# First stage of a hybrid Hyena/attention/MoE layer: modulation product in four 32-column array tiles, x read once, filter normaliser applied after the inverse transform

### What is the reference?

```python
mod = silu_c @ w_mod[l] + b_mod[l]            # w_mod: 1024 x 6144
mod_c = silu_cc @ w_mod[l] + b_mod[l]
sh1, sc1, g1, sh2, sc2, g2 = jnp.split(mod[:, None, :], 6, axis=-1)
csh1, csc1, cg1, csh2, csc2, cg2 = jnp.split(mod_c, 6)
hx = modulate(rms_norm(x, norm1_g[l]), sh1, sc1)
hc = modulate(rms_norm(ctx, norm1_g[l]), csh1, csc1)
# q, k, v from hx and hc; attention
...
kern = jnp.concatenate([h_fwd, jnp.zeros((1, HYENA_WIDTH), F32), h_bwd[1:][::-1]], axis=0)
return kern / jnp.sum(jnp.abs(kern), axis=0, keepdims=True)
...
u = (v * x1).astype(F32)
U = jnp.fft.rfft(u, n=2 * L, axis=1)
K = jnp.fft.rfft(kern, axis=0)
y = jnp.fft.irfft(U * K[None], n=2 * L, axis=1)[:, :L]
y = (y + u * bias.astype(F32)) * x2.astype(F32)
# output projection and gated residual; then 16 experts (w_gate, w_up, w_down) and a second gated residual
```

### Which lines change?

1. w_mod comes in units of 512 rows x 512 columns, two for each of 12 column blocks. The eight row chunks of 128 of a block are spread over four column groups of the array: chunk j and chunk 4+j add up in PSUM partitions 32j to 32j+31, of which only rows 32j and 32j+1 (c and c_ctx) hold anything. The stationary operand is silu_p, 128 x 32, zero but for two columns. ScalarE copies the 98 rows out (part). A product with a 0/1 matrix (sel) adds the four groups and gives columns for shift and scale, or the gate on 128 partitions; the bias rows of the gates sit in part from row 100 on.
2. Blocks 8 to 11 are done between the spectrum tiles of the first side.
3. The separate reading of x and ctx for the statistics is gone. Square, sum and root of tile i+1 are taken in the second stage, inside modulate1 and normalise of tile i.
4. The filter is not scaled: absolute values are taken tile by tile on ScalarE, added up on GpSimd, hyena_bias is multiplied by the sum and added to the filter's row 0, ScalarE only copies the spectrum tiles out, and the reciprocal (4 columns) is applied to the inverse transform's result.
5. wqkv is loaded after the first two x tiles; wqkv_lo is computed after row scaling of tile 0, behind the spectrum.

```diff
-    def mod_unit(pe, n, j):
+    def mod_unit(pe, n):
+
+        b, h = n // 2, n % 2
         pe.wait_ge(wm_in[n % 3], 16 * (n // 3 + 1))
-        gate = j in gatu
-        ps = bank[4 + n % 2]
-        if n >= 2:
-            pe.wait_ge(S["mrow_ok"], n - 1)
-        for k in range(DK):
-            lhs = silu_b[:, k, :] if gate else silu_c[:, k, :]
-            last = pe.matmul(ps[0:P if gate else 2, 0:256], lhs, wmod[:, n % 3, k, :],
-                             start=(k == 0), stop=(k == DK - 1) and not gate)
...
+        if h == 0 and b >= 2:
+            pe.wait_ge(S["part_ok"], b - 1)
+        for j in range(4):
+            last = pe.matmul(bank[4 + b % 2][32 * j:32 * j + 32, :], silu_p[:, 4 * h + j, :], wmod[:, n % 3, j, :],
+                             start=(h == 0), stop=(h == 1))
+        last.then_inc(S["mod_ps"], 1)
+
+    def mod_sums(pe, b):
+
+        pe.wait_ge(S["part_ok"], b + 1)
+        if b < COLB:
+            for q in range(4):
+                last = pe.matmul(bank[7][:, 8 * b + 2 * q:8 * b + 2 * q + 2], part[0:98, b % 2, q * P:(q + 1) * P],
+                                 sel[0:98, 0:2], start=True, stop=True)
         else:
...
+            last = pe.matmul(bank[6][:, :], sel[:, 2 + m * P:2 + (m + 1) * P], part[:, b % 2, :], start=True, stop=True)
+        last.then_inc(S["sel_ps"], 1)
...
@@ PE, first stage @@
-        for n in range(STAT0, MU):
...
-            unit(n)
+        for n in range(10, 16):
+            mod_unit(pe, n)
+            if n % 2 == 0:
+                mod_sums(pe, n // 2 - 1)
...
             transform(pe, bank[i % 4], side, tile, (vsum, vdif)[side], vsum, fwd).then_inc(S["kps"], 1)
+            if i < NCLS:
+                mod_unit(pe, 16 + i)
+                if i % 2 == 0:
+                    mod_sums(pe, 7 + i // 2)
...
@@ GpSimd @@
-            pool.dma_start(xstat[:, i % 2, :], src).then_inc(xs_in[i % 2], 16)
+        for i in range(2 * TT):
+            pool.wait_ge(S["habs_ok"], i + 1)
+            pool.drain()
+            last = pool.tensor_tensor(habs[:, 0, :], habs[:, 0, :], habs[:, 1 + i % 4, :], ALU.add)
...
@@ ScalarE @@
+        def tile_square(i, h, par):
+            act.wait_ge(xt_in[par], h * 16 + 16)
+            act.activation(xsq[:, :], xt[:, par, :], ACT.Square, accum_out=stat[:, 0, par:par + 1]
+                           ).then_inc(S["ssq_ok"], 1)
+
+        def tile_root(i, par):
+            act.wait_ge(S["var_ok"], i + 1)
+            act.activation(stat[:, 2, par:par + 1], stat[:, 1, par:par + 1], ACT.Sqrt).then_inc(S["sqrt_ok"], 1)
+
+        for i in range(2 * NCLS):
+            act.wait_ge(S["kps"], i + 1)
...
+            act.activation(kslot(i), bank[i % 4][:, :], ACT.Copy).then_inc(S["kmul"], 1)
...
         def modulate1(i, h, par):
             w = 1 if is_ctx(i) else 0
+            ahead = not (isinstance(i, int) and i == KT - 1)
+            if ahead:
+                tile_square(i + 1, h + par, 1 - par)
             act.wait_ge(S["xT_ps"], i + 1)
             need(act, "hs_ok", i)
             for k in range(DK):
                 last = act.activation(hfull[:, k, :], bank[6 + k // 4][:, (k % 4) * P:(k % 4 + 1) * P], ACT.Identity,
                                       bias=mod_t[:, k, w:w + 1], scale=scale1[:, k, w:w + 1])
             last.then_inc(S["full_ok"], 1)
+            if ahead:
+                tile_root(i + 1, 1 - par)
...
@@ VectorE @@
-            v.tensor_tensor(kslot(i), bank[i % 4][:, :], invn[:, :], ALU.mult).then_inc(S["kmul"], 1)
...
         def normalise(i, h, par):
 
+            ahead = not (isinstance(i, int) and i == KT - 1)
+            if ahead:
+                variance(i + 1, 1 - par)
             v.wait_ge(S["full_ok"], i + 2)
-            if not (isinstance(i, int) and i == KT - 1):
+            if ahead:
+                root(i + 1, 1 - par)
                 scale_rows(i + 1, h + par, 1 - par)
...
+            v.scalar_tensor_tensor(mix_hy[:, c, :], ysum[:, :, :].rearrange("p a b -> p (a b)"), invn[:, c:c + 1],
+                                   x2_all[:, c, :], ALU.mult, ALU.mult).then_inc(S["mixhy_ok"], 1)
```

More of the change, by code:

```diff
@@ L39 @@
 Q8 = math.sqrt(0.5)
+GROW = 100
 def constants():
@@ L92, in constants @@
     rope = np.stack([np.cos(an), np.sin(an)], 1)
+    sel = np.zeros((P, 2 + 2 * P))
+    for g in range(4):
+        for w in (0, 1):
+            sel[32 * g + w, w] = 1.0
+        sel[32 * g, 2:] = 1.0
+    for m in (0, 1):
+        sel[GROW + m, 2 + m * P:2 + (m + 1) * P] = 1.0
     return {
+        "sel": np.ascontiguousarray(sel, f32),
         "fwd": np.ascontiguousarray(fwd, f32), "inv": np.ascontiguousarray(inv, f32),
@@ L141, in build @@
     scale2 = at("scale2", [P, DK], 18.875)
-    rstd = at("rstd", [P, KT], 19)
-    stat = at("stat", [P, 3, KT], 19.0625)
+    stat = at("stat", [P, 5, 2], 19)
+    invn = at("invn", [P, HC], 19.0625)
     ones = at("ones", [P, P], 19.25)
-    silu_b = at("silu_b", [P, DK, P], 28)
+    part = at("part", [P, 2, 512], 22)
+    bias_r = at("bias_r", [1, HYW], 26)
+    silu_p = at("silu_p", [P, DK, 32], 29)
+    sel = at("sel", [P, 2 + 2 * P], 30)
+    xsq = at("xsq", [P, DM], 22)
     gate_b = at("gate_b", [P, 2, DM], 32)
@@ L167, in build @@
     kout2 = at("kout2", [P, 4, HYW], 100)
[L168 to L171, removed]
     kslot = lambda n: (kout, kout2)[n // NCLS][:, n % 4, :]
[L173 to L177, removed]
+    wmod = at("wmod", [P, 3, 4, 512], 200)
+    names = """ident_in rows_in filt_in decay_in fwd_in bias_in brow_in cols_ps cols_ok silu_ok silup_ok
+        l1_ps l2_ps sin_in sin_ok l3_ps h_ok habs_ok hacc_ok habs_sum norm_ps hbias_ok invn_ok v_ok kps kmul
+        mod_ps part_ok sel_ps gate_ok sel_in part_z ssq_ok sqrt_ok var_ok ones_ok""".split()
     S = {n: sem(n) for n in names}
     wm_in = [sem(f"wm_in{i}") for i in range(3)]
-    xs_in = [sem(f"xs_in{i}") for i in range(2)]
     kst = [sem(f"kst{i}") for i in range(4)]
[L182 to L187, removed]
+    MU = 24
+    MB = MU // 2
+    order = [0, 1, 2, 3, 6, 7, 8, 9, 4, 5, 10, 11]
+    COLB = 8
     C0, S0, NY, C4, S4 = 0, 128, 256, 384, 512
@@ L213, in transform @@
         return last
[L215 removed]
+    def mod_unit(pe, n):
+        b, h = n // 2, n % 2
         pe.wait_ge(wm_in[n % 3], 16 * (n // 3 + 1))
[L218 to L232 removed]
+        if h == 0 and b >= 2:
[10 more added lines that the diff above has]
+                                 sel[0:98, 0:2], start=True, stop=True)
+        else:
+            m = (b - COLB) // 2
+            if b == COLB:
+                pe.wait_ge(S["hbias_ok"], 1)
+            else:
+                pe.wait_ge(S["gate_ok"], b - COLB)
+            last = pe.matmul(bank[6][:, :], sel[:, 2 + m * P:2 + (m + 1) * P], part[:, b % 2, :], start=True, stop=True)
+        last.then_inc(S["sel_ps"], 1)
     qk_all = at("qk_all", [P, KT, NH, HD], 88)
@@ L551, in load_wmod @@
             sp.dma_start(wmod[:, n % 3, :, :],
-                         t["w_mod"][0, :, j * 256:(j + 1) * 256].rearrange("(k p) c -> p k c", p=P)
+                         t["w_mod"][0, h * 512:(h + 1) * 512, j * 512:(j + 1) * 512].rearrange("(k p) c -> p k c", p=P)
                          ).then_inc(wm_in[n % 3], 16)
+        sp.dma_start(sel[:, :], t["sel"]).then_inc(S["sel_in"], 16)
         for n in range(4):
@@ L557, in _, with load_wqkv @@
         sp.dma_start(decay[:, :, :], t["decay"].rearrange("(t p) c -> p t c", p=P)).then_inc(S["decay_in"], 16)
-        sp.dma_start(bias_b[:, :], t["hyena_bias"][0:1, :].to_broadcast([P, HYW])).then_inc(S["bias_in"], 16)
-        for g, o in ((0, 2 * DM), (1, 5 * DM)):
-            sp.dma_start(gate_b[0:1, g, :], t["b_mod"][0:1, o:o + DM]).then_inc(S["brow_in"], 16)
+        sp.dma_start(bias_r[:, :], t["hyena_bias"][0:1, :]).then_inc(S["bias_in"], 16)
+        sp.wait_ge(S["part_z"], 1)
+        for b in range(COLB, MB):
+            r, o = GROW + (b - COLB) // 2, order[b] * 512
+            sp.dma_start(part[r:r + 1, b % 2, :], t["b_mod"][0:1, o:o + 512]).then_inc(S["brow_in"], 16)
+        for n in range(4, 8):
+            load_wmod(n)
         sp.dma_start(fwd[:, :, :], t["fwd"]).then_inc(S["fwd_in"], 16)
-        for n in range(4, MU):
+        for n in range(8, MU):
             load_wmod(n)
[L566 to L569, removed]
+        def load_wqkv():
+            sp.wait_ge(S["mod_ps"], MU)
+            for k in range(0, DK, 2):
+                sp.dma_start(wqkv[:, k:k + 2, :], t["w_in"][0, k * P:(k + 2) * P, 0:QKVW].rearrange(
+                    "(k p) c -> p k c", p=P)).then_inc(S["wqkv_in"], 16)
         sp.dma_start(rope[:, :, :, :, :].rearrange("p t a b c -> p t (a b c)"),
@@ L580, in load_x @@
             sp.dma_start(xt[:, par, :], src).then_inc(xt_in[par], 16)
+            if isinstance(i, int) and i == 1:
+                load_wqkv()
         def copy_h(i, h, par):
@@ L595, in load_wh @@
                 if isinstance(c, int) and c == 0:
+                    if g == 0:
```

(178 more changed lines are left out.)

25 lines of the change are left out of this document (8 added, 17 removed).

### What does the profiler show before the change?

How to read it: one execution, slowest core, us unless ns; L and a number is a source line. 1 busy time by engine, 2 the same in 40 slices (tenths; PEclk the granted TensorE clock), 3 DMA queues, 4 the chain that set the end, 5 groups by cost and what they waited for, 6 DMA issues and landing times.

```text
span 2546.5 us, 31766 instructions
## 1 busy us (share of the span) xinstructions
PE 2375.3 (93%) x11196; PEld 1850.2 (73%) x11196; DVE 1818.6 (71%) x1566; ACT 1454.1 (57%) x1552; POOL 393.2 (15%) x248
## 2 busy tenths in 40 slices
PE   8998899989998981999999999999999999999998
PEld 3547787446665771888888888888888888888886
DVE  5545544455555437888897897897897897897895
ACT  2313221126666332777776776776776776776774
POOL 0016400306554000010110110110110110110110
PEclk9999899989999985999999999999999999999999
DMA  8944311310000335999999999999999999999994
GB/s 270 302 150 136 100 50 48 124 35 1 1 0 12 113 110 186 371 366 374 380 363 365 373 367 358 377 370 352 375 364 357 376 365 357 376 363 358 376 369 163
DMA packets 325928, 652.50 MB, mean 256 GB/s; under 512 B 14277, under 2 KB 100681, under 8 KB 325164
## 3 DMA queue, kind: packets, MB, share of 16 engines
q1 hardware_dynamic: 317700, 622.97, 69.0%
q0 software_dynamic: 7616, 27.27, 3.6%
q10 hardware_dynamic: 488, 0.42, 0.1%
HBM read 621.26 MB, written 20.97 MB: 252 GB/s over the span
## 4 chain that ended last, share of the span: by engine, by line
issue 67%; PE 17%; POOL 8%; POOLq 4%; DMA 1%; DVE 1%; ACT 1%; DVEq 0%; ACTq 0%; SPq 0%
POOL prob L750 4%; PE psum L211 4%; PE psum L285 3%; PE psum L286 3%; PE psum L287 3%; PE psum L224 3%; POOLq L779 1%; POOL xg L764 1%; POOLq L781 1%; POOL out L782 1%; POOL rtmp L724 1%; POOLq L726 1%; PE psum L826 1%; POOLq L717 0%; DMA wmod<-in_w_mod 0%
## 5 line engine op out<-in xcount | busy, mean ns | idle before, releaser
L1838 DVE TENSOR_TENSOR lring<-wring,hring 128x2048 fp32r<-128x2048 f32 (+1 forms) x528 | 1164.5, 2254 | 166.7 <-ACT hring L1391 166.7
L1391 ACT ACTIVATE hring<-wring 128x2048 fp32r<-128x2048 f32 (+1 forms) x528 | 955.2, 1892 | 29.8 <-PE psum L287 26.4
L285 PE MATMUL psum<-hring,xe_hi 128*128 128x512 f32 (+1 forms) x1536 | 585.6, 381 | 19.6 <-DVE lring L1838 12.4
L287 PE MATMUL psum<-hring,xe_lo 128*128 128x512 f32 (+1 forms) x1536 | 574.1, 374 | 0.0
L286 PE MATMUL psum<-lring,xe_hi 128*128 128x512 f32 (+1 forms) x1536 | 572.6, 373 | 0.0
L285 PEld LDWEIGHTS psum<-hring,xe_hi 128*128 128x128 f32 x1536 | 291.9, 190 | 70.6 <-DVE lring L1838 14.9
L287 PEld LDWEIGHTS psum<-hring,xe_lo 128*128 128x128 f32 x1536 | 291.7, 190 | 53.0
L286 PEld LDWEIGHTS psum<-lring,xe_hi 128*128 128x128 f32 x1536 | 292.7, 191 | 48.4
L285 PE MATMUL psum<-hring,hidT_hi 128*128 128x512 f32 (+1 forms) x704 | 275.9, 392 | 1.4 <-DVE hidT_lo L1852 1.4
L1403 ACT ACTIVATE hidT_hi<-psum 128x512 fp32r<-128x512 f32 x96 | 54.0, 563 | 390.4 <-PE psum L1103 390.4
L286 PE MATMUL psum<-lring,hidT_hi 128*128 128x512 f32 (+1 forms) x704 | 274.8, 390 | 0.0
(11 more groups left out here) (283 smaller groups left out, 2963.4 us busy)
## 6 DMA issues: line engine op xcount, KB each, us to landing
wring<-in_w_gate SPq DMA_DIRECT2D x160, 1024.0 KB, 7.8
wring<-in_w_up SPq DMA_DIRECT2D x160, 1024.0 KB, 9.4
wring<-in_w_down SPq DMA_DIRECT2D x160, 1024.0 KB, 8.8
wmod<-in_w_mod SPq DMA_DIRECT2D x24, 1024.0 KB, 8.2
wring<-in_w_gate SPq DMA_DIRECT2D x16, 768.0 KB, 8.7
wring<-in_w_up SPq DMA_DIRECT2D x16, 768.0 KB, 8.0
wring<-in_w_down SPq DMA_DIRECT2D x16, 768.0 KB, 8.5
wh<-in_w_in SPq DMA_DIRECT2D x12, 512.0 KB, 4.3
```

What stands on the lines that cost most here:

```text
L285: pe.matmul(ps, hi, w_hi, start=first, stop=False)
L287: return pe.matmul(ps, lo, w_hi, start=False, stop=last)
L1391: act.activation(hring[u % RH][0:r, 0:c], wring[u % RW][0:r, 0:c], ACT.Copy).then_inc(S["hi_ok"], counts(i, u))
L1838: v.tensor_tensor(lring[u % RW][0:r, 0:c], wring[u % RW][0:r, 0:c], hring[u % RH][0:r, 0:c].bitcast(fp32), ALU.subtract).then_inc(S["lo_ok ...
```

### What were the times without the change?

| | |
|---|---|
| time, median of 3 runs | 2551.02 us (2547.09 to 2567.22) |
| profiled execution, own time | 2548.54 us |
| its span | 2546.5 us |
| mean granted TensorE clock | 0.967 |
| PE / DVE / ACT / POOL busy | 93% / 71% / 57% / 15% of the span |
| HBM read, written | 621.26 MB, 20.97 MB |
| hs_lo of the first and the last QKV tile start at | 185.4 us, 286.3 us |

### What did the forecast say?

TensorE was taken to bound the first stage, the load-to-hs_lo chain the second; nothing behind QKV changes. 2551 - 30 + 38 gave about 2558 us, 8 in 10 between 2532 and 2584.

### Did it help?

The edit hardly moved the run time (+0.31%).

| | before | after |
|---|---|---|
| time, median of 20 runs each | 2550.55 us (18 of them 2544.07 to 2567.22) | 2560.03 us (2556.74 to 2564.35) |
| ratio, 95% interval | | 1.0031 (1.0017 to 1.0046) |
| profiled execution, own time / span | 2548.54 / 2546.5 us | 2564.35 / 2562.5 us |
| first hs_lo of the QKV tiles starts | 185.4 us | 168.5 us |
| last (tenth) hs_lo starts | 286.3 us | 303.7 us |

The changed kernel is 9.5 us slower by the medians. (The ratio compares the means without the two slow executions of the kernel before, which took 2759.86 and 3489.61 us.) In the profiled pair the second stage starts 16.9 us earlier and ends 17.4 us later: from the first hs_lo to the tenth it takes 135.2 us where it took 100.9. The span differs by 16.0 us, so what lies behind the second stage changes it by little more than 1 us.

A forecast was written before the change was run, and what follows sets the result against it.

The forecast's parts named there:

- 30 us gained in the first stage: First hs_lo of the second stage: expected at some 155 us, 30 us earlier than 185.4.
- some 40 lost in the second: QKV tile loop: 8 x 17 + 9 = 145 us against 101, about 40 us lost.
- The rival: Tile loop: added ScalarE and VectorE work and half clock lengthen it; stays 15 us or more wherever loaded; no chance given.
- how the column groups overlap: Modulation product, first stage: neighbours overlap by pairs, about 1.8 us a unit, 43 us in all, where 89 before.
- its faster side: All four groups at once, some 3 us longer a tile: 2533 us or lower; faster by over 1% 0.12.
- The spectrum was to end near 145 us: First stage: the spectrum, which ended at 182.6 us before, should end near 145 us.
- The tail behind it: Between spectrum and first hs_lo: wqkv_lo, square, hfull, root and split of tile 0 in sequence, about 11 us, was 3.
- The wait that the prediction took off the path: First stage: VectorE's sum of absolute values leaves the path; no separate size given.
- Near 17 us a tile: Second stage: landing followed by square, hfull, root, row scaling and split; near 17 us a tile, for eight tiles.
- The last step: End of the QKV tile loop: the 9 us added to 8 x 17 in the 145 us.
- the root: Tile loop, on ScalarE and VectorE behind hfull: about 2 us a tile.
- 10.6 us a tile, load included: Old tile loop: load lands 7.6 us after hs_lo, then row scaling and split 3 us; 11.2 on average.

### Why was the prediction right, and where its steps missed?

The prediction said 2558 us: 30 us gained in the first stage, some 40 lost in the second. Measured were 2560.03 us, with 16.9 gained and 34.3 lost in the profiled pair. The time and the cause of the loss were right; three sizes were not, and the clock of the first stage was not foreseen.

**The main cause.** The change moved the row statistics of x into the tile loop of the QKV stage, onto a chain that began with a load. SyncE issues the load of tile i+1 behind the copies of tile i-1, which wait for that tile's hs_lo. The tile lands 7.4 to 8.3 us after the end of hs_lo (the low part of the split tile, the last step before the products). Before, only row scaling and split followed the landing. Now ScalarE squares tile i+1 first and does hfull, the modulation of tile i, behind that, so that square (1.25 us), hfull (2.9), root with its Newton step (1.5), row scaling and split follow the landing: 16.1 us a tile over the first eight steps where it was 11.7. With the statistics left out of the loop the kernel took 2524.33 us. That is 35.7 us less than 2560.03: what the statistics cost in this place, 3.9 us of it in the profiles ahead of the first tile. With no statistics at all the kernel is 26.2 us faster than the 2550.55 of before; 26.2 gained and 35.7 lost are the measured 9.5 us.

**It was the place of the work, not the work.** With all statistics kept and only the load issued ahead of the copies, the kernel took 2531.97 us. With the square put behind hfull it took 2548.10 us. The rival, that more work per tile and a lower clock made the loop long, would have left both at about 2560. The granted clock of the loop did fall, from 0.92 to 0.80, and came back to 0.90 with the load ahead; it went with TensorE's waiting, and no instruction of TensorE stands in the chain that sets the 16.1 us.

**First step that missed: how the column groups overlap.** The prediction took the two instructions of an fp32 product for a pair that blocks its neighbours, 1.8 us a unit of four products. Measured were 1.06 us at the full clock against 3.62 us for the same eight instructions on one group, a factor of 3.4. The groups do run at once; the prediction had held that possible on its faster side, with about 1 us a unit. The Trainium skill, page "TensorE: Matmul & The Clock Gate", section "Part 3: Packing small matmuls — row/col tiling", reports a measured speedup of 2.38 for three column tiles with 512 columns; the trace agrees and carries it to four tiles in fp32. With all products on one group the kernel took 2585.71 us, so the groups are worth 25.7 us, and that net: with one group TensorE hardly idled, had its full clock, and did the third filter product in 14.0 us instead of 27.7. That the units became 0.7 us cheaper than forecast did not bring the first stage to its end sooner than forecast, since other things held it.

**Second step that missed: the first stage's end.** The spectrum was to end near 145 us and ended at 158.2 in the profile of the changed kernel, the slowest of its executions, and at 152.6 to 156.8 us in the profiles of three variants with the same first stage. The tail behind it, 10.3 us, was as forecast. The first tile's hs_lo came at 168.5 us, and at 163.0 and 167.4 us in the two variants that keep that tail: 17 to 22 us gained where 30 were forecast. The wait that the prediction took off the path came back on another engine. The sum of absolute values, VectorE's before, was done by about 69.3 us; GpSimd's is done at 68.4 us, and the vectors of the transform start at 77.2 us where they started at 76.6. Timeline of the changed kernel:

```profile
62.67 4.58 DVE L1555 TENSOR_TENSOR hdif<-hfwd,hbwd 128x4096 f32<-128x4096 f32 x1
63.40 4.98 POOL L721 TENSOR_TENSOR habs<-habs 128x512 f32<-128x512 f32 x1 [0.43 <-ACT habs L1222]
68.48 4.42 DVE L1557 TENSOR_TENSOR hfwd<-hfwd,hbwd 128x4096 f32<-128x4096 f32 x1 [1.23 <-POOLq L723]
```

GpSimd's last addition takes 4.98 us where the others take 1.27; it starts while VectorE's large subtraction runs and ends 1.1 us after it. After that the units wait for w_mod. The windows of the changed kernel (busy us of each engine, granted clock, DMA share, GB/s) show that the queue moved little when there was time, and was kept busy after:

```profile
20.00:34.00 14.00, 10.88 (x36) 3.12 (x36) 6.01 (x7) 1.95 (x3) 0.00 (x0) 0.50 1.04 386
34.00:62.00 28.00, 28.00 (x40) 10.69 (x40) 10.98 (x17) 10.04 (x16) 18.00 (x15) 0.50 0.41 167
62.00:76.00 14.00, 14.00 (x66) 5.90 (x58) 9.97 (x4) 1.82 (x3) 5.95 (x2) 0.55 0.77 261
76.00:91.60 15.60, 12.05 (x72) 4.64 (x64) 14.85 (x15) 1.20 (x2) 0.00 (x0) 0.68 0.97 341
```

During the third filter product, from 34 to 62 us, no unit is computed; the ring of three fills, and from 50 to 62 us nothing is moved at all. From 76 us on the units come at the pace of the transfers, 341 GB/s where 386 is the highest in these rows.

**What the prediction did not see: the clock in the first stage.** It expected the granted clock to fall in the second stage only. In the first, TensorE ran from 20 us to about 74 us at 1.2 GHz, half its clock, after idle times of 0.56 and 1.48 us between short tiled bursts, and again from about 82 to 95 us; the filter product took 27.7 us instead of 14.0. With idle products in those gaps TensorE ran at 2.4 GHz from about 24 us to the end of the filter product, which took 14.0 us, but the kernel took 2558.48 us, only 1.6 us less. GpSimd's sum was the next limit: it ended at 65.3 us, only 3 us earlier than without the idle products. How the 8 to 13 us by which the first stage ended late divide between clock, sum and transfers stays open. The profile with the idle products has the end of the spectrum at 153.1 us, but the one with only the x loads issued earlier has it at 152.6 us, with a filter product of 27.67 us; and neither the sum nor the transfers were undone by themselves.

**Third: the tile loop was over-sized.** Near 17 us a tile was forecast and 16.1 measured over the first eight steps; 40 us forecast, 34.3 measured in the profile. The last step took 6.6 us where 9 were forecast, the root 1.5 where it was about 2. The errors of the two stages had opposite signs, 8 to 13 us less gained and 6 less lost. Nor did the forecast's own terms add up to its sum: 8 x 17 + 9 is 145 us, 44 more than 101; the text made 40 of it and the sum 38, and with 44 the forecast would have been 2565 us. That 2551 - 30 + 38 came within 2 us of the median owes something to both, and so to luck.

**What the change is worth without the flaw.** With the load of x issued ahead of the copies in both, the kernel before takes 2539.82 us and the changed one 2531.97, 7.9 us less. The old loop was held by the load as well, which the prediction said in its steps (10.6 us a tile, load included) but did not price; it is some 10 us there and 28 in the changed kernel.

### What carries over to other kernels?

Before work is moved into a loop to save a separate pass, find the transfer or wait that closes the loop, and see whether the new work stands in front of it or behind. Behind a landing load every microsecond counts in each turn; the same work under the load, or the load issued one step earlier, gave back most of it (28 of 36 us here). Small idle times between short bursts can also cost TensorE its full clock, as they did here; filling them gave back only 1.6 us, with another engine 3 us behind as the next limit. And a step that leaves one engine for another is off the path only if the new engine ends earlier: here GpSimd finished its sum within 1 us of where VectorE had.

### What did the runs show of the hardware?

- Four column groups of 32 run at once also for fp32 products of two instructions each: eight instructions in 1.06 us, against 3.62 us on one group.
- With the square put behind hfull, a VectorE product of one element per partition with both operands in SBUF took 0.16 us alone and 0.69 or 0.79 us when it started while a GpSimd product on SBUF ran, and ended with it. A tensor-scalar instruction of the same size at 192.42 us, with GpSimd busy from 192.24 to 193.10 us, kept its 0.15. In the other direction a GpSimd addition of 1.27 us took 4.98 in the changed kernel, where it started behind a VectorE subtraction that had still 3.9 us to run. The Trainium skill, page "SBUF — State Buffer", section "Who interferes with whom", calls the port pair that the two share an exclusive lock and states that a VectorE instruction with two SBUF inputs contends with a GpSimd instruction that reads SBUF; the trace agrees.
- The third filter product (64 rows, 32 instructions, unbroken) kept the clock that it met: 27.67 us when TensorE came to it at half clock, 14.00 us when at full clock. In the changed kernel TensorE worked from 28.7 to about 74 us without a gap and at half clock.
- The recorded clock reads 1.00 from the start of a trace to the first change in it: with the load of x issued ahead it reads 1.00 in every stretch up to 74 us while the filter product takes 27.67 us, the pace of the half clock. The durations tell.
